# One block for load, norm, projection and compression on the recent path of a decoder trunk, with 48 products of the ones matrix ahead of the first tile of x

## The edit

`recent_front` takes the place of the three blocks on the recent path. In words:

- **Norm.** x is rounded and split without the norm (XH from x times gain on ScalarE, XL on VectorE); the drains of the strips multiply by `rstd` instead. Squares are added up over the tiles on GpSimd, and the sum is split once and summed over features by 4 products of 512 columns after the first pair.
- **Load.** x comes in 8 transfers of 512 KB, with the first two strips of weights between the first of them. TensorE starts the first pair once tile 0 and strip 8 are split.
- **Warming.** While it waits, TensorE multiplies the ones matrix with itself 48 times (128 columns) into a PSUM bank that nobody reads.
- **Compression.** `cmp_w1` is cut into 8 strips that pass through the same two slots; each is split into high and low part, and TensorE runs 192 products in fp32r over 258 columns in place of 64 in fp32 over 315. The copies into blocks become splits (16 copies on ScalarE, 16 subtractions on VectorE).
- **Order.** All is one list of 29 jobs, with the small steps hung between them by hand. Value transposes follow the strips that they need; the gate strip comes fifth.
- **Moved on.** Splits of the first group's keys, packing of the gates, and the transfers of lower, fold, kext and the second group's qext go into the attention; new waits there hold the first scores back for them. PSUM slots are three; tables lie elsewhere in memory.

```diff
+COMPRESS_JOBS = [[("comp", which, half, first) for half in range(2) for first in range(2)] for which in range(2)]
+JOBS = ([("strip", n) for n in (8, 9, 10, 11)] + [("gate",)] + [("strip", n) for n in (12, 13)] + COMPRESS_JOBS[0]
+        + [("strip", n) for n in (14, 15)] + COMPRESS_JOBS[1] + [("strip", n) for n in range(16, 20)]
+        + [("strip", n) for n in range(KT)])
+WARMING = 48
...
+            sp.dma_start(m.gains[:], gains).then_inc(gains_in, 16)
+            for k in range(KT):
+                sp.dma_start(m.H[:, k, :], x[:, k, :]).then_inc(x_in[k], 16)
+                if k < 2:
+                    load(k)
...
+            for k in range(1, KT):
+                pool.wait_ge(squared, k + 1)
+                before = sq[:, 0, :] if k == 1 else acc[:]
+                nc.gpsimd.tensor_tensor(acc[:], before, sq[:, k % 4, :], ALU.add).then_inc(accumulated, 1)
+                pool.wait_ge(accumulated, k)
...
+            extras = {3: [lambda: x2_high_parts(0, 0)], 4: [lambda: x2_high_parts(0, 1)], 7: [sigmoid],
+                      9: [lambda: gelu(0, 0)], 11: [lambda: gelu(0, 1), lambda: x2_high_parts(1, 0)],
+                      12: [lambda: x2_high_parts(1, 1), keys_high],
+                      15: [lambda: gelu(1, 0)], 17: [lambda: gelu(1, 1)], 18: [comp_values_high],
+                      20: [lambda: values_high(0)], 21: [lambda: values_high(1)], 22: [lambda: values_high(2)],
+                      24: [lambda: values_high(3)], 26: [lambda: queries_high(0)], 27: [lambda: queries_high(1)]}
+            for k in range(KT):
+                x_tile(k)
+                if k < 2:
+                    split(k)
+            act.wait_ge(accumulated, KT - 1)
+            nc.scalar.copy(acc_hi[:], acc[:]).then_inc(acc_high, 1)
+            split(2)
+            root()
...
+                    for r in range(KT):
+                        for w, part in ((m.WHI, 0), (m.WHI, 1), (m.WLO, 0)):
+                            last = nc.tensor.matmul(out[:, 0:COMP_COLS], w[:, slot, r, :],
+                                                    x2[part][:, r, first:first + COMP_COLS],
...
+            pe.wait_ge(rounded, 1)
+            for n in range(WARMING):
+                nc.tensor.matmul(m.PS[:, 7, 0:P], m.ones[:], m.ones[:], start=True, stop=True)
+            for k in range(KT):
+                pe.wait_ge(x_low, k + 1)
+                for n in range(2):
+                    if k == 0:
+                        pe.wait_ge(st.low, n + 3)
+                    last = strip_tile_products(nc, out_psum(n), m.WHI[:, n], m.WLO[:, n], m.XH, m.XL, k, KT, EVERY)
...
 FIRST = {
-    "act": {-1: [("table",), ("comp_exp",)], 4: [("comp_keep", 0)], 5: [("comp_keep", 1)]},
-    "dve": {-1: [("comp_scores",), ("comp_total",)], 1: [("importance",), ("compare", 0), ("compare", 1), ("compare", 2)],
+    "act": {-1: [("table",), ("k_high", 1), ("k_high_again", 1), ("comp_exp",), ("k_high", 0), ("k_high_again", 0)], 4: [("comp_keep", 0)], 5: [("comp_keep", 1)]},
+    "dve": {-1: [("gates",), ("comp_scores",), ("comp_total",)], 1: [("importance",), ("compare", 0), ("compare", 1), ("compare", 2)],
...
-    "pool": {-1: [("comp_probs",), ("comp_adds",)], 1: [("count", 0), ("count", 1), ("count", 2)], 3: [("comp_gate",)]},
+    "pool": {-1: [("k_low", 1, 0), ("k_low", 1, 1), ("comp_probs",), ("comp_adds",), ("k_low", 0, 0), ("k_low", 0, 1)], 1: [("count", 0), ("count", 1), ("count", 2)], 3: [("comp_gate",)]},
...
+            for b in (1, 0):
+                nc.gpsimd.dma_start(buf.kb[HD:HD + EXT, b, :], tables["kext"][:, b]).then_inc(qext_in, 16)
+            next_ext(1)
...
+                if v == 0:
+                    pe.wait_ge(qext_in, 48)
+                pe.wait_ge(k_low, 4 * g + 2 * (2 - b))
+                pe.wait_ge(k_high, 4 * g + 2 * (2 - b))
...
-    load_input(nc, m, tag, x, gains, place, norms[0])
-    nsa_projection(nc, m, tag, asked, norms[0], nsa_in, nsa_gate, gate_b, queries=span)
-    recent_compress(nc, m, b, tag, cmp_w1, cmp_w2, cmp_pe, tables)
+    recent_front(nc, m, b, tag, x, gains, place, nsa_in, nsa_gate, gate_b, cmp_strips, cmp_w2, cmp_pe, tables)
```

More of the change, by code:

```diff
@@ L400, in drain @@
                 cols = columns(s)
[L401 to L405, removed]
+                nc.vector.tensor_copy(m.proj[:, order[s], cols.all], strip_psum(m, slot)[:, 0:cols.cols]).then_inc(st.drained, 1)
             dve.sem_inc(st.low, 2)
@@ L1752 @@
 CENTRE = 832
[L1755 to L1772, removed]
@@ L1795, in value_copies @@
[L1795 to L1807, removed]
@@ L1817, in _, with split @@
         @block.scalar
         def _(act):
[L1819 to L1827, removed]
+            def split(n):
+                if n < N:
+                    st.split_high(act, n, n % 2, n // 2 + 1, cols=width(JOBS[n]))
@@ new lines, in gelu, with sigmoid @@
+            def gelu(which, half):
+                act.wait_ge(st.drained, 2 + OUTPUTS.index(8 + 6 * which + 2 * half) + 1)
+                if which and not half:
+                    act.wait_ge(kready, 1)
+                nc.scalar.activation(gel[:, half, :], hid[:, 0:GROUPS * NCP], ACT.Gelu_apprx_tanh,
+                                     bias=hid[:, GROUPS * NCP:GROUPS * NCP + 1]).then_inc(gelled, 1)
+            def sigmoid():
+                act.wait_ge(biased, 1)
+                nc.scalar.activation(m.gates[:, 4:], m.gates[:, 4:], ACT.Sigmoid).then_inc(gated, 1)
@@ L1860, in _ @@
+            for k in range(KT):
[6 more added lines that the diff above has]
+            root()
+            for n in range(2, N):
+                split(n + 1)
+                for step in extras.get(n, ()):
+                    step()
         @block.vector
         def _(dve):
-            nc.vector.memset(gel[:], 0.0).then_inc(zero, 1)
@@ L1873, in _, with split, x_tile @@
-            last.then_inc(placed, 1)
-            for n in range(4):
+            def split(n):
+                if n < N:
+                    st.split_low(dve, n, n % 2, cols=width(JOBS[n]))
+            def x_tile(k):
+                dve.wait_ge(x_high, k + 1)
+                nc.vector.scalar_tensor_tensor(out=m.XL[:, k, :], in0=m.H[:, k, :], scalar=m.gains[:, 0, k:k + 1],
+                                               in1=m.XH[:, k, :].bitcast(F32), op0=ALU.mult,
+                                               op1=ALU.subtract).then_inc(x_low, 1)
@@ L1878, in _, with queries_low @@
                 last.then_inc(v_low, 1)
-            for j in range(2):
+            def queries_low(j):
                 for par in range(2):
@@ L1915, in _ @@
+            for n in range(2, N):
+                if n == 2:
+                    drain(0)
+                drain(n - 1)
+                split(n + 1)
+                for step in extras.get(n, ()):
+                    step()
+            drain(N - 1)
         @block.tensor
         def _(pe):
-            for n in range(4):
-                if n >= 2:
-                    pe.wait_ge(v_low, n - 1)
-                for kt in range(QT):
-                    last = nc.tensor.transpose(strip_psum(m, 2 + n % 2)[:, kt * P:(kt + 1) * P],
-                                               m.proj[:, 16 + n, kt * P:(kt + 1) * P], m.ident[:])
-                last.then_inc(turned, 1)
@@ new lines, in _ @@
+            pe.wait_ge(rounded, 1)
+            pe.wait_ge(acc_low, 1)
+            pe.wait_ge(made, 4)
+            for part in (acc_hi, acc_lo):
+                for cols in EVERY.parts:
+                    last = nc.tensor.matmul(strip_psum(m, 3)[:, cols], m.ones[:], part[:, cols], start=(part is acc_hi),
+                                            stop=(part is acc_lo))
+            last.then_inc(summed, 1)
+            for n in range(2, N):
+                multiply(n)
+                for step in extras.get(n, ()):
+                    step()
@@ L2112, in recent_attention, with _ @@
     with nc.Block() as block:
+        @block.sync
+        def _(sp):
+            sp.dma_start(buf.lower[:], tables["lower"]).then_inc(first_in, 16)
+            sp.dma_start(buf.fold[:], tables["fold"]).then_inc(first_in, 16)
+            sp.wait_ge(first_in, 32)
         @block.scalar
```

460 lines of the change are left out of this document (318 added, 142 removed).

## The computation

```python
a = _rmsnorm(h, mix_norm_g[i])                       # x * rsqrt(mean(x*x) + eps) * g
proj = h @ w_in                                      # q (1024), kc, vc, ksl, vsl, kw, vw (256 each), gates (48)
gates = sigmoid(gt + gate_b)
kc = _compress(kc, cmp_pe[0], cmp_w1[0], cmp_w2[0])  # 63 blocks of 32 tokens, step 16, for each of 4 groups:
vc = _compress(vc, cmp_pe[1], cmp_w1[1], cmp_w2[1])  #   gelu((blk + pe).reshape(32 * 64) @ w1) @ w2
...                                                  # compressed, selected and window attention, gated sum
```

## Where the time went without the edit

| | before |
|---|---|
| median of 3 runs | 1116.12 us (1114.69 to 1117.3) |
| the profiled execution | 1113.34 us |
| its span (slowest core, core 0) | 1111.6 us; 1099.5 to 1111.6 over the cores |
| TensorE busy | 958.3 us (86%) |
| VectorE, ScalarE, GpSimd busy | 643.3, 539.3 and 162.3 us |
| transfers | 113.48 MB, 102 GB/s in the mean |

### Its profile

The page is one execution under the profiler, slowest core; times in us unless marked ns, Lnnn a source line. Parts: engine busy times, 40 slices in busy tenths (PEclk is TensorE's granted clock), DMA queues, the critical chain, the costliest instruction groups (busy, mean ns, idle before and its releaser), DMA issues. The chain is left out here.

```text
span 1111.6 us, 15052 instructions; the slowest of 8 cores (1099.5 to 1111.6 us)
## 1 busy us (share of the span) xinstructions
PE 958.3 (86%) x5692; PEld 857.7 (77%) x5692; DVE 643.3 (58%) x1007; ACT 539.3 (49%) x901; POOL 162.3 (15%) x222
## 2 busy tenths in 40 slices
PE   3699999598598989898668999999977999569996
PEld 2578889466487979797668999999977999447775
DVE  3722124432698988987445454454445777467885
ACT  6511012432568777876353433333354445257775
POOL 0000000111657575742000000000000000000000
PEclk9799999788699999999788999999996999779998
DMA  5211113430000000000323555455433333099992
GB/s 152 77 57 40 55 55 99 114 104 1 1 1 8 1 8 1 2 1 2 114 79 111 146 158 141 145 153 150 137 100 104 111 111 103 30 338 310 333 330 100
DMA packets 32576, 113.48 MB, mean 102 GB/s; under 512 B 5476, under 2 KB 6024, under 8 KB 31728
## 3 DMA queue, kind: packets, MB, share of 16 engines
q1 hardware_dynamic: 31424, 110.74, 32.1%
q0 software_dynamic: 1072, 1.69, 0.6%
HBM read 111.89 MB, written 0.52 MB: 101 GB/s over the span
## 5 line engine op out<-in xcount | busy, mean ns | idle before, releaser
L144 PE MATMUL PS<-XH,WHI 128*128 128x320 f32 (+2 forms) x872 | 278.6, 337 | 40.3 <-DVE XL L234 23.3
L144 PE MATMUL PS<-XL,WHI 128*128 128x320 f32 (+2 forms) x872 | 274.4, 333 | 0.0
L144 PE MATMUL PS<-XH,WLO 128*128 128x320 f32 (+2 forms) x872 | 274.2, 332 | 0.0
L326 ACT CAST WHI<-W 128x1024 fp32r<-128x1024 f32 (+2 forms) x121 | 124.4, 1028 | 193.5 <-PE PS L144 176.7
L144 PEld LDWEIGHTS PS<-XH,WHI 128*128 128x128 f32 x872 | 169.5, 195 | 54.2 <-DVE XL L234 24.3
L331 DVE TENSOR_TENSOR WLO<-W,WHI 128x1024 fp32r<-128x1024 f32 (+2 forms) x121 | 145.4, 1201 | 83.7 <-ACT WHI L326 83.1
L144 PEld LDWEIGHTS PS<-XL,WHI 128*128 128x128 f32 x872 | 169.6, 194 | 8.6
L144 PEld LDWEIGHTS PS<-XH,WLO 128*128 128x128 f32 x872 | 169.3, 194 | 8.6
L2369 DVE TENSOR_TENSOR rppr<-PS,rppr 128x384 fp32r<-128x384 f32 (+2 forms) x160 | 84.5, 558 | 15.7 <-ACT rppr L2169 15.0
L3032 DVE TENSOR_TENSOR tail_wlo<-tail_ring,tail_whi 128x1024 fp32r<-128x1024 f32 x74 | 87.1, 1222 | 9.6 <-ACT tail_whi L2996 8.0
L2169 ACT CAST rppr<-PS 128x384 fp32r<-128x384 f32 (+2 forms) x160 | 74.5, 485 | 37.1 <-PE PS L2499 35.1
(11 more groups left out here) (236 smaller groups left out, 1592.8 us busy)
## 6 DMA issues: line engine op xcount, KB each, us to landing
tail_ring<-tail_w SPq DMA_DIRECT2D x74, 512.0 KB, 9.3
W<-w SPq DMA_DIRECT2D x60, 512.0 KB, 3.8
W<-sb_in SPq DMA_DIRECT2D x24, 512.0 KB, 3.8
W<-nsa_in SPq DMA_DIRECT2D x20, 512.0 KB, 3.5
H<-x SPq DMA_DIRECT2D x4, 1024.0 KB, 11.8
cw1r<-cmp_w SPq DMA_DIRECT2D x2, 2048.0 KB, 14.9
W<-nsa_out SPq DMA_DIRECT2D x8, 512.0 KB, 3.9
W<-w SPq DMA_DIRECT2D x8, 384.0 KB, 3.2
```

The source lines that it names most:

```text
L144: last = nc.tensor.matmul(out[:, span.psum(part)], w[:, k, :], x[:, k, part], start=(k == 0 and w is whi and x is xh), stop=(k == n - 1 an ...
L326: self.nc.scalar.copy(self.m.WHI[:, slot, 0:n, 0:cols], self.m.W32[:, slot, 0:n, 0:cols]).then_inc(self.high, 1)
```

## Measured

Change in run time: -4.3%.

The changed kernel takes 1067.56 us (median of 4 runs, 1065.82 to 1068.07); the kernel before, run beside it, 1115.4 us (4 runs, 1111.46 to 1117.3). The ratio is 0.9573, with a 95% interval of 0.9544 to 0.9602. The forecast was 1064 us, 1055 to 1073: the median lies 3.6 us above it and inside the range. The profiled execution took 1065.82 us, and its longest span is core 5's.

A forecast was written before the change was run, and what follows sets the result against it. The prediction took TensorE to bound the strips, with waits around them. Gains of 25.5, 23.6 and 2.4 us put core 0 at 1060.1, core 4 at 1060.9; 1.7 beyond the span and half of 2.8 gave 1064 us, range 1055 to 1073.

The forecast's parts named there:

- The start: From the kernel's beginning to the third strip: it begins at 37.9 us in place of 63.4, a gain of 25.5.
- Split and low part give 14.2: First pair of strips: strip 9 lands at 11.9 us, is ready at 14.2, and both strips can run from there.
- The clock: First pair of strips: a low TensorE clock still costs 2.4 us on the slowest core, 0 as the other end.
- Third strip to attention: Strips, transposes and compression up to the attention: 181.2 us against 204.8, a gain of 23.6.
- waits of TensorE for WLO inside the compression: Sign of being wrong, in the compression: TensorE waits for weights' low parts because loads are too slow.
- Behind the attention's start: Attention's start: compressed scores take 2.4 us instead of 4.8; moved work counts 0, with 3 us as upper end.
- The rest to the end: After the attention's start: distances carried over, core 4's being 843.7 us, so core 4 ends slowest at 1060.9.
- the tail doesn't take the gain: Rival, in the tail: cores closer together share memory bandwidth, costing 2 to 4 us, inside the range; no chance given.
- the price of plain 32-bit ones: Rival, in the compression: fp32r products cost as much as fp32, 60 us more, 1124 us in all; chance 0.02.
- the clock stays low through the first pair: Rival, at the start: 16 strip-tiles at twice the price, 21.8 us instead of 2.4, 1083 in all; chance 0.04.
- the moved work costs 3 to 6 us: Rival, at the attention's start: moved work holds the attention back 3 to 6 us, 1069 in all; chance 0.13.
- All bounds on the good side: Rival, compression and start: 0.12 us a product and no clock lost at the start, 1057 us; chance 0.17.

The follow-up runs named there:

- experiment 3: The changed kernel with the keys' extra rows on a semaphore of their own, apart from the queries' extra rows: 1064.25 us, ratio 0.9569 to the kernel before.
- experiment 1: The changed kernel without the 48 products of the ones matrix: 1065.14 us, ratio 0.9575 to the kernel before.
- the four experiments: Four variants of the changed kernel: no warming; wide warming; separate semaphore for keys' extra rows; the latter two plus sum inside third strip: 1065.14, 1068.1, 1064.25, 1069.0 us.
- experiment 2: The changed kernel with the 48 products of 128 columns replaced by 24 of 512 columns: 1068.1 us, ratio 0.9591 to the kernel before.

## Looking back

### Why the prediction came out as it did

The forecast of the time held, but partly by luck: three terms missed by about 4 us each and cancelled. On core 0 the third strip came 3.7 us later than predicted, the stretch from there to the attention was 5.0 us shorter (176.2 against 181.2), and the rest behind the attention's start was 3.8 us longer (844.8 against 841.0). Before rounding this is +2.4, 1062.5 against 1060.1.

**The start (37.9 predicted, 41.58 measured).** The step that failed is strip 9: "Split and low part give 14.2", counted from a landing at 11.9. It starts at 17.25 on core 0 and 17.44 on core 5. Two things hold its split, and they end nearly together: its landing and ScalarE's order. Core 0 of the changed kernel: the time from strip 9's issue at 2.67 to its landing, the window between the landings of strip 8 (7.66) and of strip 9 (13.54), and ScalarE around the split:

```profile
W<-nsa_in SPq DMA_DIRECT2D x1, 512.0 KB, 10.9
...
7.66:13.54 5.88, 5.88 (x25) 5.49 (x25) 2.85 (x3) 3.27 (x4) 0.00 (x0) 1.00 0.94 268
...
12.49 1.04 ACT L1916 ACTIVATE fsqr<-H 128x1024 f32<-128x1024 f32 x1
13.56 1.05 ACT L326 CAST WHI<-W 128x1024 fp32r<-128x1024 f32 x1
```

The first 1 MB landed at 7.66 (predicted 8.23). The next 1 MB took 5.9 us and not 3.4: 268 GB/s over 5.88 us is 1.6 MB, so at least a third of what moved was for the tiles behind. I had let the transfers land one after the other at the full rate. Over the eight cores strip 9 landed between 12.3 and 13.5 us instead of 11.9 (core 5: 13.10). But the split stands in ScalarE's order behind both passes over tile 1, which itself landed at 11.2 to 11.7, and the second of them, the square, ends at 13.2 to 13.7. So on core 0 the split waits for both, and on the other seven for the order, 0.4 to 1.2 us beyond the landing. An earlier landing of strip 9 alone would have changed nothing; the square behind the split would have brought 0.7 us in the mean, and none on core 0. The rest of the delay is VectorE's low part. The rows of core 5, first ScalarE and then VectorE:

```profile
12.58 1.04 ACT L1916 ACTIVATE fsqr<-H 128x1024 f32<-128x1024 f32 x1
13.53 1.03 ACT L326 CAST WHI<-W 128x1024 fp32r<-128x1024 f32 x1
```

```profile
12.80 1.28 DVE L1999 SCALAR_TENSOR_TENSOR XL<-H,gains,XH 128x1024 fp32r<-128x1024 f32 x1
14.59 2.80 DVE L331 TENSOR_TENSOR WLO<-W,WHI 128x1024 fp32r<-128x1024 f32 x1 [0.51 <-ACT WHI L326]
17.31 1.27 DVE L1999 SCALAR_TENSOR_TENSOR XL<-H,gains,XH 128x1024 fp32r<-128x1024 f32 x1
18.86 16.44 DVE L1999 SCALAR_TENSOR_TENSOR XL<-H,gains,XH 128x1024 fp32r<-128x1024 f32 x5 [0.27 <-ACT XH L1912]
...
38.66 1.22 DVE L2098 TENSOR_TENSOR facclor<-faccr,facchir 128x1024 fp32r<-128x1024 f32 x1 [3.36 <-ACT facchir L1983]
39.80 1.22 DVE L331 TENSOR_TENSOR WLO<-W,WHI 128x1024 fp32r<-128x1024 f32 x1
```

The split begins 1.6 us later than the 11.9 of the prediction. Then its low part takes 2.80 us where the same instruction takes 1.22 at 39.80: another 1.6 (on core 0 it takes 2.56). In that time GpSimd makes its first addition. GpSimd's timeline, same kernel and core:

```profile
13.78 2.53 POOL L1888 TENSOR_TENSOR faccr<-fsqr 128x1024 f32<-128x1024 f32 x1 [12.06 <-ACT fsqr L1916]
17.92 19.63 POOL L1888 TENSOR_TENSOR faccr<-faccr,fsqr 128x1024 f32<-128x1024 f32 x6 [1.61 <-ACT fsqr L1916]
```

The residuals of VectorE repeat it. At 12.80 and at 17.31 one takes 1.28 and 1.27; both began ahead of an addition (13.78 and 17.92) and ran into it. Beside the six additions five take 16.44, 3.3 each, while an addition takes 3.27. That the two engines take turns by whole instructions, and the one that began first keeps its time, fits all these rows. But no run took one of them away, so it is read from the trace and not shown by experiment. It has two effects. The additions end at 37.55 on core 5 instead of "about 28": I had costed this as a bound, "3.5 us each, ready at about 39, cost 4 us", and taken the other end. And VectorE, which I gave 1.23 a tile, needs 3.3 against TensorE's 2.72, so on core 5 it is as late as TensorE. Core 5, which loses no clock, then waits for the sum, as its timeline of TensorE shows:

```profile
37.76 0.61 PE L144 MATMUL PS<-XH,WLO 128*128 128x512 f32 x2
39.99 0.71 PE L2193 MATMUL PS<-facchir,ones 128*128 128x512 f32 x2 [1.62 <-issue]
40.53 0.62 PE L2193 MATMUL PS<-facclor,ones 128*128 128x512 f32 x2
41.08 0.73 PE L144 MATMUL PS<-XH,WHI 128*128 128x512 f32 x2
```

The profile says "issue" there; the low part of the sum, VectorE's L2098, ends at 39.88, 0.1 us ahead of its reader. Core 0 has no such wait: its fifteen strip-tiles from 17.25 take 20.4 plus the clock's loss. There the miss is strip 9's lateness (3.0 us: 1.6 for landing and order, 1.4 for split and low part), and the reuse of a weight slot and its split at the end of the pair (0.7).

**The clock.** "I take the loss of 2.4 us as still there on the slowest core, with 0 as the other end" held on core 0: from 17.25 to 22.54 it makes 6.2 pairs at 0.855 instead of 0.455, 2.5 us. On core 5, the slowest in this execution, pairs are at 0.46 from 18.02 on, and only the three of strip 8 at 13.03 were slow, which lie in a wait. Over the cores, products behind strip 9's start are slow on six of eight in the changed kernel, on five of eight in experiment 3's, which has the 48 products too, and on seven of eight without them (experiment 1). One execution of each doesn't tell whether the 48 do anything here. The prediction's other end was wrong, though: it priced "no clock lost at the start" at 2.4 us, and by the cores that lost none it is about 0.5, because the sum of squares then sets the end.

**Third strip to attention (181.2 predicted, 176.2 and 175.6 measured).** Two prices failed, both to the good side, and two waits took a part of it back. Core 0, timeline of TensorE: a product of the compression, the last wait in it, and the transposes of one value strip:

```profile
91.54 0.28 PE L2132 MATMUL PS<-fx20r,WHI 128*128 128x258 f32 x1
91.66 0.28 PE L2132 MATMUL PS<-fx21r,WHI 128*128 128x258 f32 x1
91.78 0.28 PE L2132 MATMUL PS<-fx20r,WLO 128*128 128x258 f32 x1
...
136.85 0.38 PE L2132 MATMUL PS<-fx20r,WHI 128*128 128x258 f32 x1 [1.13 <-DVE WLO L331]
...
185.60 1.03 PE L2170 MATMUL PS<-ident,proj 128*128 128x128 f32 x8
186.39 0.39 PE L144 MATMUL PS<-XH,WHI 128*128 128x320 f32 x1
```

Starts in the compression are 0.12 apart, not the 0.14 taken from the row nearest in columns. For 192 of them that is 23.0 us instead of 26.9. The bound from the wide strips, 0.227 less their extra columns, was the right one. The "Back-to-back issue gap" of the Trainium skill's page "TensorE: Matmul & The Clock Gate", an estimated 0.110 us, is about 10 ns short of these starts, closer than the value I took; the sum goes by the measured 0.12. (The 0.28 is the length of a record, which overlaps the next; the price is the distance of the starts.)

The second price is the transposes. Eight of them take 0.79 us from their start to the next product, 0.1 us each instead of 0.23. The 3.68 for sixteen in the earlier trace rows came directly after a wait of 12.66 us; a row behind a long pause was the wrong one to price work that now comes in the middle of a busy stretch.

Added up from the starts on core 0, all transposes take 3.6 us instead of 8.3, the compression with its waits 25.1 instead of 26.9, the strips 1.1 more than predicted, gate strip and second layers 0.3 more. That is the 5.0. The compression did not get the whole 3.9 of its cheaper products, and this is the consequence that the prediction named for them: jobs of 2.9 us leave two of them 5.8 for a load, a split and a low part. Here a load of a strip of `cmp_w1` took 4.1 us in the median on core 0 and up to 5.0, not 3.5; the one ahead of the 1.13 us was issued at 129.51 and landed at 134.47, and ScalarE stood for it:

```profile
134.49 1.05 ACT L326 CAST WHI<-W 128x1024 fp32r<-128x1024 f32 x1 [3.41 <-DMA W<-cmp_strips]
```

So one of the prediction's signs of being wrong, waits of TensorE for WLO inside the compression, did show: 1.4 us on core 0, 1.1 on core 5, none on cores 3 and 4.

**Behind the attention's start.** The compressed scores take 2.4 us as predicted (core 5: 216.66 to 219.07). The moved work was counted at 0 with 3 us as the end. The first unit stands 6.7 us behind the start on core 0 and not 5.5 (6.3 to 8.0 over the cores, so core 4 just touches the 8 us that were to count as wrong), and the first product of attention values, in the mean of the cores, 33.3 us behind it against 32.4 before. So what moved there costs 0.9 us in the mean, net of what the scores save; on core 0, where the prediction put both, the distance fell by 0.5 us, from 33.4 to 32.9, and not by 2.4. GpSimd's timeline of core 5 shows the cover:

```profile
219.14 2.60 POOL L2497 TENSOR_TENSOR rkbr<-proj,rkar 64x512 fp32r<-64x512 f32 x2 [0.41 <-ACT rkar L2359]
223.29 1.26 POOL L2461 TENSOR_TENSOR rcompr<-rcompr,rdenr 128x640 f32<-128x640 f32 x1 [1.55 <-DVE rdenr L2560]
```

The low keys end at 221.74, and GpSimd then waits 1.55 us for VectorE's denominators: the probabilities and their sums, which the fold reads, hang on the exponentials and not on the keys. Experiment 3 agrees, as a first unit 1 us earlier moved next to nothing behind it.

**The rest to the end.** From the attention's start core 0 needs 844.8 us where I had 841.0, 843.4 less the 2.4 of the scores. Core 5 needs 847.4 and needed 839.0 before; core 4 needs 840.2 and needed 843.7. Which core is last changes from one execution to the next: in the four runs of the changed kernel it is core 5, 2, 2 and 1. Core 4, which I named as slowest with 1060.9, ended at 1057.4. The prediction carried one core's distance over, and the longest of eight is a few microseconds above a typical one; the 1.4 us for the runs' offset did not cover it. The profiled execution's 1.7 us beyond its span came out as said. The rival that the tail doesn't take the gain is not borne out: from the attention's start to the end the cores need 841.2 us in the mean against 839.6 before, of which 0.9 lie ahead of the first value product, and the kernels of the four experiments need 839.1 to 844.1.

**The rivals.** That the compression's products could come at the price of plain 32-bit ones, 60 us more, is refuted by 0.12 us a product. That the clock stays low through the first pair is refuted too: on all eight cores the pairs are at 0.46 us from 23 us on at the latest. That the moved work costs 3 to 6 us is refuted by the net 0.9. "All bounds on the good side" had its 0.12 us a product, but not its start.

### What to carry to other kernels

Price an operation by a row from the same surroundings: the transposes behind a 12.66 us pause stood at 0.23 us and cost 0.1 in a busy stretch. When work is given to an idle engine, ask what it does to the durations beside it, and put a range on these and not on the new instruction alone. When many transfers are issued at once, don't count on the first to land alone at the full rate: here strip 9 landed 0.4 to 1.6 us late, as the tiles behind moved beside it. And look at what stands ahead in the engine's order: even on time it would have found ScalarE with the square of tile 1. Before warming TensorE, ask what ends the stretch if its clock never falls: here the cores that kept it gained about 0.5 us and then waited for the sum.

### What the runs showed of the hardware

- 48 products of 128 columns with their own weight load, back to back for 10.5 us, began 0.215 us apart, like the small products of the compressed scores at the low level (4.8 us for 22), and strip 8's products after them began at 1.2 GHz on all eight cores. 24 products of 512 columns in the same place took 7.12 us where the low level takes 10.3.
- The granted clock of the profile can say 1.00 where the records are at half rate: the first and second windows below are of the changed kernel, core 0, TensorE only, and its pairs stand 0.85 us apart both there and on to 22.54. In experiment 2 the column shows 0.50 for the same picture on core 0. The distance of equal products is the surer reading.

```profile
13.00:17.00 4.00, 1.50 (x4) 1.00 1.01 346
17.00:21.00 4.00, 3.75 (x9) 1.00 1.06 326
```

- A VectorE instruction over 128x1024 took 1.22 to 1.28 us with GpSimd idle and 3.3 us next to GpSimd's additions of the same size, which took 3.27 us themselves (2.5 for the first). The transfers that GpSimd issued from 37.85 on had no such effect on VectorE at 38.66 (1.22 us).
- A transfer of 512 KB landed 3.5 us after its issue in the kernel before (median), and 10.9 us after it at the start of the changed kernel (core 0, strip 9), where the tiles of x were moving beside it.
